# Feed-forward gate and up products: weights stationary with 256 tokens moving, against tokens stationary with 512 weight columns moving

## The chip, the core and the metric

The kernel runs on one core of a Trainium2 chip. Its five engines run side by side, each on its own instruction stream, and meet at semaphores: TensorE (PE) multiplies, VectorE (DVE) and ScalarE (ACT) do elementwise work, GpSimd (POOL) has next to nothing to do here, and SyncE (SP) issues nearly all DMAs. The metric is the device time of one execution in microseconds.

## What is computed

Two layers over 256 tokens of width 1024. Each layer is a feed-forward block, a token mixer (windowed attention, a gated linear recurrence and chunked gated linear attention) and a second feed-forward block, each behind an RMS norm that is modulated by a condition vector. The change is in the four feed-forward blocks alone:

```python
def swiglu(h, w_i, w_o):                       # h 256x1024, w_i 1024x5632, w_o 2816x1024
    a, g = jnp.split(h @ w_i, 2, axis=-1)      # a is "up", g is "gate"
    return (jax.nn.silu(g) * a) @ w_o
...
h = modulate(rms_norm(x, norm_g[l, 0]), sh1, sc1)
x = x + 0.5 * g1[:, None, :] * swiglu(h, w_ff_in[l, 0], w_ff_out[l, 0])
```

## The kernel before

**Three products for one.** All large products are made from rounded halves. A value v is split into a high part (v rounded to the type FP32R, on ScalarE) and a low part (v minus its high part, on VectorE), and a product of two such pairs is three matmuls: high by high, high by low, low by high. Activations lie transposed, features on the 128 partitions and the 256 tokens along the row (`h_hi`, `h_lo`, eight chunks of 128 features).

**Slabs.** Weights come in slabs of 1 MB (128x2048). SP loads slab p into one of RAW = 4 buffers as two DMAs of 512 KB (`load`, L337) once the low part of slab p-4 has been made. ScalarE's `hi` (L957, issued at L964) makes the high part into one of SPLIT = 3 buffers once TensorE has finished slab p-3, VectorE's `lo` (L1432, issued at L1438) the low part, and TensorE waits for the low part before it begins the slab. Every engine passes the slabs in the order of their numbers, which `ff_slabs` (L261) gives.

**A feed-forward block** has NF = 11 pieces of 256 hidden features. Each piece takes three slabs: gate (1024x256), up (1024x256) and down (256x1024). Gate and up are made by `product` (L494) through `slab_tile` (L482, matmuls at L490): the weights are stationary, 128x128 at a time, and the 256 tokens move, so that the result has the hidden features on the partitions. A slab is 2 column halves by 8 chunks by 3 matmuls, 48 in all, and fills one PSUM bank (bank 4 for gate, 5 for up). ScalarE takes the silu of bank 4 (128x512, L1033), VectorE multiplies it with bank 5 (L1551, into `t512b`), ScalarE and VectorE split the product into `hid_hi` and `hid_lo` (L1056, L1555), and `out_block` (L630) multiplies these, as moving operand, with the down slab: 48 matmuls with 256 columns moving, which add into banks 0 to 3 over all 11 pieces. TensorE's order is gate of piece j+1, down of piece j, up of piece j+1.

**The first pieces.** Piece 0 of three of the four blocks starts before the norm is known (`lead`, L611, 258 columns moving); its bias and scale come in later (L1542 to L1548). In the very first block it is made by `rows_halves` (L503, matmuls at L514 and L520), which follows the chunks of h as they become ready; the other three use that for the gate of piece 1.

**Other work in these stages.** VectorE also makes the condition's modulation vectors by halves of a block: `weigh` (L1319, L1329 and L1335, four passes over 128x512) and, for every second half, `fold_block` (L1340, L1346 and L1350). `FF_HALVES` says how many halves stand in which piece: two in pieces 1, 2, 7 and 8, one in 3 to 6. Their loads stand in SP's queue behind that of the slab after down of piece j-1 (`ada_after`, L310). At the end of a block follow the residual (L1502) and the next norm's lead.

**Forms met elsewhere.** The stages between the feed-forward blocks hold plain f32 matmuls (L752: 128x256, two records for one matmul), 128x128 transposes by TensorE (L698, L808), and in L680 a product with only 16 output columns, of which the stationary operand is 128x16 and 258 columns move.

Of the kernel before, what the change touches and what calls it, by code (L numbers as in the profile page):

```python
# [104 lines left out]
def build(nc, x, c, w_ada, b_ada, norm_g, w_ff_in, w_ff_out, w_in, qk_norm_g, attn_sinks, rel_bias,  # L105
# [3 lines left out]
    with ctx:  # L109
# [3 lines left out]
        def sem(name):  # L113
# [98 lines left out]
         sq_ready, ss_done, rstd_ready, hf_ready, hhi_ready, h_ready, silu_ready, hid_made, hid_hi_ready, hid_ready,  # L212
# [10 lines left out]
             "sq_ready ss_done rstd_ready hf_ready hhi_ready h_ready silu_ready hid_made hid_hi_ready hid_ready "  # L223
# [23 lines left out]

        def slab_rows(buf, slot):

            return buf[:, slot, :].rearrange("p (c n) -> p c n", c=2)  # L250
# [10 lines left out]
        def ff_slabs(l, f):  # L261

            k = SLABS * l + K_FF[f]
            gate_in = [k] + [k + 2 + 3 * j for j in range(NF - 1)]
            up_in = [k + 1] + [k + 4 + 3 * j for j in range(NF - 2)] + [k + 30]
            down = [k + 3 + 3 * j for j in range(NF - 2)] + [k + 31, k + 32]
            return gate_in, up_in, down
# [68 lines left out]
        def _(sp):  # L336
            def load(p, src, to=None, pair=False):  # L337
# [5 lines left out]
                if pair:  # L343
                    halves_of = [(to[:, :, g * P:(g + 1) * P], src[:, :, g, :]) for g in range(2)]
                else:
                    n = to.shape[1] // 2
                    halves_of = [(to[:, h * n:(h + 1) * n, :], src[:, h * n:(h + 1) * n, :]) for h in range(2)]
# [33 lines left out]
            for l in range(DEPTH):  # L381
# [15 lines left out]
                def ff(f):  # L397
                    gate_in, up_in, down = ff_slabs(l, f)

                    def block_in(p, base, j):  # L400
                        load(p, ffi_v[:, l, f, :, base + j * 256:base + (j + 1) * 256])

                    if l or f:
                        block_in(gate_in[0], FF, 0)
                    block_in(up_in[0], 0, 0)
                    for j in range(NF):
                        if j + 1 < NF:
                            block_in(gate_in[j + 1], FF, j + 1)
                        if j + 2 == NF:
                            block_in(up_in[j + 1], 0, j + 1)  # L410
                        load_rows(down[j], ffo_v[:, l, f, j, :, :])
                        if j + 2 < NF:
                            block_in(up_in[j + 1], 0, j + 1)
# [65 lines left out]
        def _(pe):  # L479
# [119 lines left out]
            for l in range(DEPTH):  # L599
# [26 lines left out]
                def ff(f, q):  # L626
                    gate_in, up_in, down = ff_slabs(l, f)
                    norm = 3 * l + q

                    def out_block(p, j, hid, final=False):  # L630
                        pe.wait_ge(lo_ready, p + 1)
                        pe.wait_ge(hid_ready, hid)
                        for t in range(C):
                            last = slab_tile(p, t, ps[:, t // 2, (t % 2) * T:(t % 2 + 1) * T],
                                             (hid_h[j % 2], hid_l[j % 2]), n=2, rows=True, clear=j == 0 and t % 2 == 0)
                            if final and t in (1, 3, 5):
                                last.then_inc(bank_done, 1)
# [6 lines left out]

                    if norm == 0:
                        pe.wait_ge(par_ready, 2)
                        pe.wait_ge(rstd_ready, 1)
                        rows_halves(gate_in[0], 4, 0)
                        product(up_in[0], 5, (h_hi, h_lo))
                    else:  # L650
                        lead(gate_in[0], 4, norm, *((3,) if q == 2 else (2, 3)))
                        lead(up_in[0], 6, norm)
                    for j in range(NF):
                        n = NF * (2 * l + f) + j
                        if j == 0 and norm:
                            pe.wait_ge(lead_scaled, norm)
                            rows_halves(gate_in[1], 4, norm)
                        elif j + 1 < NF:
                            pe.wait_ge(silu_ready, n + 1)
                            product(gate_in[j + 1], 4, (h_hi, h_lo))  # L660
                        if j == 8:
                            ada_group(*ff_groups(l, f)[0])
                        if j + 2 == NF:
                            if len(ff_groups(l, f)) > 1:
                                ada_group(*ff_groups(l, f)[1], s=4)
                            pe.wait_ge(hid_made, n + 1)
                            product(up_in[j + 1], 5, (h_hi, h_lo))
                        out_block(down[j], j, n + 1, final=j + 1 == NF)
                        if j + 2 < NF:
                            pe.wait_ge(hid_made, n + 1)  # L670
                            product(up_in[j + 1], 5, (h_hi, h_lo))
# [234 lines left out]
        def _(act):  # L906
# [47 lines left out]
            for l in range(DEPTH):  # L954
# [57 lines left out]
                def ff(e, q):  # L1012
                    gate_in, up_in, down = ff_slabs(l, e)
                    if l == 0 and e == 0:
                        hi(up_in[0])
                        pieces(q)
                    else:
                        if e == 0:
                            hi(gate_in[0])
                            hi(up_in[0])  # L1020
                            expand(q, 0, 1, 2, 3)
                        else:
                            shift_column(3 * l + q)
                            hi(gate_in[0])
                            expand(q, 0, 1)
                            hi(up_in[0])
                            expand(q, 2, 3)
                        norm(q, gate_in[1])
                        pieces(q, lead_silu=True)

                    def silu(p):
                        act.wait_ge(slab_done, p + 1)
                        f(t512a[:, :], ps[:, 4, :], ACT.Silu).then_inc(silu_ready, 1)  # L1033

                    if l == 0 and e == 0:
                        silu(gate_in[0])
                    for j in range(NF):
                        n = NF * (2 * l + e) + j
# [9 lines left out]
                        if j + 1 < NF and (j or l == e == 0):  # L1048
                            hi(gate_in[j + 1])
                        hi(up_in[j + 1] if j + 2 == NF else down[j])  # L1050
                        if j + 1 == NF and 3 * l + q + 1 < 3 * DEPTH:
                            shift_column(3 * l + q + 1)
                        act.wait_ge(hid_made, n + 1)
                        if j > 1:
                            act.wait_ge(slab_done, down[j - 2] + 1)
                        f(hid_h[j % 2], t512b[:, :].rearrange("p (a t) -> p a t", a=2), ACT.Copy).then_inc(hid_hi_ready, 1)  # L1056
                        if j + 1 < NF:
                            hi(down[j] if j + 2 == NF else up_in[j + 1])
                            silu(gate_in[j + 1])
# [239 lines left out]
        def _(dve):  # L1299
# [129 lines left out]
            for l in range(DEPTH):  # L1429
# [38 lines left out]
                def norm(q):  # L1468
# [4 lines left out]
                    for step in range(C + 2):  # L1473
                        if step == 3 and q != 1 and (l or q):
                            gate_in = ff_slabs(l, q // 2)[0]
                            dve.wait_ge(slab_done, gate_in[0] + 1)
# [29 lines left out]
                def ff(e, q):  # L1506
                    gate_in, up_in, down = ff_slabs(l, e)
                    following = 3 * l + q + 1
                    if l or e:
                        lo(gate_in[1])  # L1510
                    norm(q)
                    if l == 0 and e == 0:
                        lo(up_in[0])

                    for j in range(NF):
                        n = NF * (2 * l + e) + j
                        if l == 0 and e == 0:
# [6 lines left out]
                            if j == 8:  # L1524
                                lam_product()
# [370 lines left out]
```

## Time and profile before

| | |
|---|---|
| time, median of 3 runs | 1571.1 us (1570.97 to 1571.48) |
| profiled execution, first to last instruction (its span) | 1569.6 us |
| what the timed runs have around such a span | about 1.5 us |
| TensorE busy / weight loads / VectorE / ScalarE | 99% / 96% / 72% / 51% of the span |
| DMA | 333.5 MB, 212 GB/s in the mean |

Only the span of the profiled execution is recorded, so its own time is taken as that span and the 1.5 us around it. A row of a group of instructions gives line, engine, operation, the tiles written and read, the shape, the count, busy time, the mean length of one in ns, and the idle time just before them with what ended it. The length of one matmul is not what it costs in a row of them: they overlap, and the step from start to start is what counts.

### The profile page before, as it was taken

The page shows a single profiled execution, that of the slowest core. Times are in us where ns is not written, and L with a number is a line of the kernel's source. Part 1 is how long each engine was busy: PE and PEld are TensorE (multiplying, and loading weights), DVE is VectorE, ACT ScalarE, POOL GpSimd, SP SyncE. Part 2 cuts the span into 40 slices and gives each one's busy share as a digit, 9 for nine tenths or more (in the row PEclk, how much of TensorE's full clock was granted, in tenths as well). Part 3 has the DMA queues.
Part 4 walks back from the last instruction along what each step waited for, and adds up shares of the span by engine and source line. Part 5 has one row for each costly group of instructions (what it writes and reads, how often), then busy time and mean ns, then how long its engine had stood idle before and what let it go on. Part 6 is the DMA issues. An engine that isn't in the chain of part 4 may idle for free.

```text
span 1569.6 us, 29266 instructions
## 1 busy us (share of the span) xinstructions
PE 1548.2 (99%) x12591; PEld 1505.5 (96%) x12591; DVE 1133.6 (72%) x1533; ACT 801.0 (51%) x970; POOL 25.2 (2%) x29
## 2 busy tenths in 40 slices
PE   7999999999999999999999999999999999999998
PEld 6999999999999999999999999999999899999998
DVE  4597777898556988775877768769855588977444
ACT  2444336888446346433464333677855544453342
POOL 0000000000100000000000000000001000000000
PEclk9899999999999999999999999999999999999999
DMA  9879855554456885778558785554454589675451
GB/s 319 305 240 278 281 165 165 150 161 136 141 162 213 301 301 205 264 258 286 201 200 280 259 291 166 147 163 149 140 156 146 171 313 314 225 254 189 162 194 49
DMA packets 284001, 333.52 MB, mean 212 GB/s; under 512 B 13084, under 2 KB 235200, under 8 KB 283872
## 3 DMA queue, kind: packets, MB, share of 16 engines
q1 hardware_dynamic: 276112, 327.40, 63.0%
q10 hardware_dynamic: 7760, 4.26, 1.1%
q8 instruction: 99, 1.62, 0.4%
q14 instruction: 30, 0.25, 0.1%
HBM read 330.23 MB, written 1.38 MB: 211 GB/s over the span
## 4 chain that ended last, share of the span: by engine, by line
PE 86%; DVE 9%; ACT 2%; issue 1%; DMA 0%; SPq 0%; DVEq 0%; ACTq 0%
PE ps L490 73%; DVE w_lo L1438 3%; PE ps L837 3%; DVE scratch L1335 1%; PE ps L552 1%; ACT w_hi L964 1%; PE ps L752 1%; DVE hf L1482 1%; DVE h_lo L1487 1%; PE ps L620 1%; PE ps L553 1%; PE ps L698 1%; DVE xT L1502 1%; PE ps L799 1%; PE ps L514 1%
## 5 line engine op out<-in xcount | busy, mean ns | idle before, releaser
L490 PE MATMUL ps<-h_hi,w_hi 128*128 128x256 f32 x2336 | 666.1, 285 | 0.6 <-DVE w_lo L1438 0.6
L490 PE MATMUL ps<-h_lo,w_hi 128*128 128x256 f32 x2336 | 660.7, 283 | 0.0
L490 PE MATMUL ps<-h_hi,w_lo 128*128 128x256 f32 x2336 | 660.7, 283 | 0.0
L1438 DVE TENSOR_TENSOR w_lo<-raw,w_hi 128x2048 fp32r<-128x2048 f32 x237 | 541.4, 2286 | 124.9 <-ACT w_hi L964 124.9
L964 ACT ACTIVATE w_hi<-raw 128x2048 fp32r<-128x2048 f32 x237 | 452.1, 1910 | 207.0 <-PE ps L490 202.7
L490 PEld LDWEIGHTS ps<-h_hi,w_hi 128*128 128x128 f32 x2336 | 447.7, 192 | 8.7 <-issue 7.1
L490 PEld LDWEIGHTS ps<-h_lo,w_hi 128*128 128x128 f32 x2336 | 447.9, 192 | 0.5 <-issue 0.5
L490 PEld LDWEIGHTS ps<-h_hi,w_lo 128*128 128x128 f32 x2336 | 447.9, 192 | 0.0
L490 PE MATMUL ps<-xm_hi,w_hi 128*128 128x256 f32 x704 | 198.2, 282 | 0.0
L490 PE MATMUL ps<-xm_hi,w_lo 128*128 128x256 f32 x704 | 197.5, 281 | 0.0
L490 PE MATMUL ps<-xm_lo,w_hi 128*128 128x256 f32 x704 | 197.3, 280 | 0.0
L1335 DVE SCALAR_TENSOR_TENSOR scratch<-eyr,cond,scratch 128x512 f32<-128x512 f32 x240 | 180.4, 751 | 10.0 <-DMA eyr<-in_w_ada_dram 1.2
L1551 DVE TENSOR_TENSOR t512b<-t512a,ps 128x512 f32<-128x512 f32 x41 | 28.2, 687 | 151.0 <-issue 84.0
L490 PEld LDWEIGHTS ps<-xm_hi,w_hi 128*128 128x128 f32 x704 | 132.9, 189 | 0.0
L490 PEld LDWEIGHTS ps<-xm_lo,w_hi 128*128 128x128 f32 x704 | 132.7, 189 | 0.0
L490 PEld LDWEIGHTS ps<-xm_hi,w_lo 128*128 128x128 f32 x704 | 132.7, 188 | 0.0
L490 PE MATMUL ps<-hid_hi,w_hi 128*128 128x256 f32 x384 | 109.2, 284 | 1.0 <-DVE hid_lo L1555 1.0
L490 PE MATMUL ps<-hid_hi,w_lo 128*128 128x256 f32 x384 | 108.2, 282 | 0.0
L490 PE MATMUL ps<-hid_lo,w_hi 128*128 128x256 f32 x384 | 108.2, 282 | 0.0
L490 PEld LDWEIGHTS ps<-hid_hi,w_hi 128*128 128x128 f32 x384 | 72.4, 189 | 1.6 <-DVE w_lo L1438 1.3
L1033 ACT ACTIVATE t512a<-ps 128x512 f32<-128x512 f32 x41 | 24.6, 600 | 95.0 <-PE ps L490 92.8
L490 PEld LDWEIGHTS ps<-hid_lo,w_hi 128*128 128x128 f32 x384 | 72.3, 188 | 0.1
(269 smaller groups left out, 1816.2 us busy)
## 6 DMA issues: line engine op xcount, KB each, us to landing
raw<-in_w_ff_in_dram SPq DMA_DIRECT2D x176, 512.0 KB, 4.7
eyr<-in_w_ada_dram SPq DMA_DIRECT2D x144, 512.0 KB, 6.9
raw<-in_w_in_dram SPq DMA_DIRECT2D x100, 512.0 KB, 4.7
raw<-in_w_ff_out_dram SPq DMA_DIRECT2D x88, 512.0 KB, 4.6
raw<-in_w_gate_dram SPq DMA_DIRECT2D x48, 512.0 KB, 4.6
raw<-in_w_branch_dram SPq DMA_DIRECT2D x48, 512.0 KB, 4.5
raw<-in_w_out_dram SPq DMA_DIRECT2D x16, 512.0 KB, 5.5
rgw<-in_rg_w_dram ACTq DMA_DIRECT2D x16, 128.0 KB, 2.2
```

The source lines that it names most:

```text
L490: last = mm(outs, a, b[:, cc, :], start=clear and cc == 0 and q == 0, stop=cc == n - 1 and q == 2, skip_group_check=True)
L514: mm(ps[:, bank, t * T:(t + 1) * T], w_of[b][:, cc, t * P:(t + 1) * P], h_hi[:, cc, :], start=cc == 0 and b == 0 and t == 0, stop=False, s ...
L552: mm(to, ada_raw(2 * b + 1)[:, cc, cols], cond[:, 4 + cc:5 + cc], start=cc == 0, stop=False)
L553: last = mm(to, acc[:, cols], ones[:, 0:1], start=not direct, stop=True)
L620: last = mm(ps[:, first_bank + t, 0:T + 2], a, b[:, cc, :], start=cc == 0 and q == 0, stop=cc == C - 1 and q == 2, skip_group_check=True)
L698: last = nc.tensor.transpose(ps[:, 4 + hh, b * P:(b + 1) * P], pr[:, hh, b * P:(b + 1) * P], ident[:, :])
L837: last = mm(ps[:, 1, m * T:(m + 1) * T], a, b, start=cc == 0 and q == 0, stop=cc == C - 1 and q == 2)
L964: f(w_hi[:, p % SPLIT, :], raw[:, p % RAW, :], ACT.Copy).then_inc(hi_ready, 1)
L1033: f(t512a[:, :], ps[:, 4, :], ACT.Silu).then_inc(silu_ready, 1)
L1335: ins = stt(acc, w[:, cc, :], by, acc, ALU.mult, ALU.add)
L1438: tt(w_lo[:, p % SPLIT, :], raw[:, p % RAW, :], w_hi[:, p % SPLIT, :].bitcast(F32), ALU.subtract).then_inc(lo_ready, 1)
L1551: tt(t512b[:, :], t512a[:, :], ps[:, 5, :], ALU.mult).then_inc(hid_made, 1)
```

## The change

Pieces 1 to 10 of each block no longer have a gate slab and an up slab. They have a "first" and a "second" slab, each with four of the eight chunks, and in each chunk 256 gate columns and 256 up columns side by side (`slab_both`). The tokens are stationary (128x128 of `h_hi` or `h_lo`) and 512 weight columns move; each half m of 128 tokens has a bank of its own, with gate in columns 0 to 255 and up in 256 to 511. The hidden piece now comes out with tokens on the partitions, so TensorE turns it back with four 128x128 transposes into bank 6 (`turn`), and ScalarE and VectorE split it from there. Silu and product are made for each half of the tokens by itself, 128x256 each, and each half is turned as it is ready. TensorE's order is now first and second slab of piece j (with the turns of piece j-1 inside the first), then down of piece j-1. Piece 0 and the down products keep their form. The halves of `weigh` stand after the low part of the first and of the second slab.

```diff
         def ff_slabs(l, f):
-            gate_in = [k] + [k + 2 + 3 * j for j in range(NF - 1)]
-            up_in = [k + 1] + [k + 4 + 3 * j for j in range(NF - 2)] + [k + 30]
-            down = [k + 3 + 3 * j for j in range(NF - 2)] + [k + 31, k + 32]
+            first = [k] + [k + 2 + 3 * j for j in range(NF - 1)]
+            second = [p + 1 for p in first]
+            down = [k + 4 + 3 * j for j in range(NF - 1)] + [k + 32]
+        def ff_banks(l, f, j):
+            return (2, 3) if l == f == 0 and j == 1 else (4, 5)
...
+                if both is not None:
+                    to = slab_both(raw, slot)
+                    halves_of = [(to[:, :, g * 256:(g + 1) * 256], src[:, :, at:at + 256]) for g, at in enumerate(both)]
...
+                    for j in range(1, NF):
+                        for half, p in enumerate((first[j], second[j])):
+                            load(p, ffi_v[:, l, f, 4 * half:4 * half + 4, :], both=(FF + j * 256, j * 256))
+                        load_rows(down[j - 1], ffo_v[:, l, f, j - 1, :, :])
...
+                    def turn(j, m):
+                        pe.wait_ge(hid_made, ff_half(l, f, j, m))
+                        for c in range(2):
+                            last = nc.tensor.transpose(ps[:, 6, c * T + m * P:c * T + (m + 1) * P],
+                                                       t512b[:, (2 * m + c) * P:(2 * m + c + 1) * P], ident[:, :])
+                        if m:
+                            last.then_inc(hid_turned, 1)
...
                         for t in range(C):
...
+                            if j + 2 == NF and t in (3, 5):
+                                turn(j + 1, (t - 3) // 2)
...
+                    def row_products(p, half, cc, m, bank, qs):
+                        k = 4 * half + cc
+                        high, low = [b[:, k, m * P:(m + 1) * P] for b in (h_hi, h_lo)]
+                        w = [slab_both(b, p % SPLIT)[:, cc, :] for b in (w_hi, w_lo)]
+                        for q in qs:
+                            last = mm(ps[:, bank, :], (high, high, low)[q], w[(0, 1, 0)[q]], start=k == 0 and q == 0,
+                                      stop=k == C - 1 and q == 2, skip_group_check=True)
+                        return last
...
+                    for j in range(1, NF):
+                        if j == 1:
+                            rows_by_chunks(first[1], 0, banks)
+                            rows_by_chunks(second[1], 1, banks)
+                        else:
+                            pe.wait_ge(lo_ready, first[j] + 1)
+                            for m in range(2):
+                                turn(j - 1, m)
+                                for cc in range(4):
+                                    last = row_products(first[j], 0, cc, m, banks[m], range(3))
+                            last.then_inc(slab_done, 1)
...
+                            pe.wait_ge(lo_ready, second[j] + 1)
+                            for m in range(2):
+                                for cc in range(4):
+                                    last = row_products(second[j], 1, cc, m, banks[m], range(3))
+                                if m == 0:
+                                    last.then_inc(rows_done, 1)
+                            last.then_inc(slab_done, 1)
+                        out_block(j - 1)
+                    out_block(NF - 1, final=True)
...
ScalarE
-                        f(t512a[:, :], ps[:, 4, :], ACT.Silu).then_inc(silu_ready, 1)
+                            f(t512a[:, m * T:(m + 1) * T], ps[:, banks[m], 0:256], ACT.Silu).then_inc(silu_ready, 1)
...
+                            hi(first[j + 1])
+                            silu(j)
+                            hi(second[j + 1])
+                            hi(down[j])
...
+                        act.wait_ge(hid_turned, (NF - 1) * (2 * l + e) + j)
+                        hid_high(j, ps[:, 6, :])
...
VectorE
+                            lo(first[j + 1])
+                            for a in halves_now[0:1]:
+                                weigh_half(a)
...
+                        for m in range(2):
+                            dve.wait_ge(silu_ready, ff_half(l, e, j, m))
+                            tt(t512b[:, m * T:(m + 1) * T], t512a[:, m * T:(m + 1) * T], ps[:, banks[m], 256:512],
+                               ALU.mult).then_inc(hid_made, 1)
...
+                            lo(second[j + 1])
+                            for a in halves_now[1:]:
+                                weigh_half(a)
+                            lo(down[j])
+                        hid_low(j, ps[:, 6, :])
```

## Rows read from the trace of the kernel before

**Rows 1.** The page: each engine's busy time, share of the span and instruction count.

```profile
PE 1548.2 (99%) x12591; PEld 1505.5 (96%) x12591; DVE 1133.6 (72%) x1533; ACT 801.0 (51%) x970; POOL 25.2 (2%) x29
```

**Rows 2.** Chain that ended last, in order of time: start, length, engine, line, count.

```profile
54.68 149.25 PE ps L490 x1248
...
631.32 137.76 PE ps L490 x1152
```

**Rows 3.** Window: engines' busy time, clock share, DMA share, GB/s; PE's waits in it.

```profile
631.00:769.00 138.00, 137.68 (x1154) 137.71 (x1154) 100.57 (x92) 53.94 (x40) 0.00 (x0) 1.00 0.76 262
...
PE ps L490 <- DVE hid_lo L1555: 0.5, 1, 0.5
```

**Rows 4.** Timeline, PE (start, length): first and last of 96 matmuls of gate and up.

```profile
71.95 0.28 PE L490 MATMUL ps<-h_hi,w_hi 128*128 128x256 f32 x1
...
83.34 0.28 PE L490 MATMUL ps<-h_hi,w_lo 128*128 128x256 f32 x1
```

**Rows 5.** Timeline, PE, first and last of 9 matmuls early on; the window's clock share, 0.50.

```profile
47.75 0.41 PE L514 MATMUL ps<-h_hi,w_lo 128*128 128x256 f32 x1
...
49.46 0.41 PE L514 MATMUL ps<-h_hi,w_lo 128*128 128x256 f32 x1
...
47.70:49.60 1.90, 1.90 (x11) 0.50 1.05 406
```

**Rows 6.** Timeline, PE: first and last of 24 matmuls of L680; its weight loads' group.

```profile
248.63 0.28 PE L680 MATMUL ps<-xm_hi,w_hi 128*16 128x258 f32 x1
...
251.34 0.28 PE L680 MATMUL ps<-xm_hi,w_lo 128*16 128x258 f32 x1
...
L680 PEld LDWEIGHTS ps<-xm_hi,w_hi 128*16 128x16 f32 x16 | 1.5, 95 | 0.3
```

**Rows 7.** Group of the weight loads of L490.

```profile
L490 PEld LDWEIGHTS ps<-h_lo,w_hi 128*128 128x128 f32 x2336 | 447.9, 192 | 0.5 <-issue 0.5
```

**Rows 8.** Timeline and group: plain f32 matmuls of L752.

```profile
274.17 1.89 PE L752 MATMUL ps<-scratch,rgw 128*128 128x256 f32 x8
...
L752 PE MATMUL ps<-scratch,rgw 128*128 128x256 f32 x64 | 15.1, 379 | 0.0
```

**Rows 9.** Timeline, PE: four transposes (L808) between FP32R matmuls.

```profile
500.22 0.28 PE L490 MATMUL ps<-h_hi,w_lo 128*128 128x256 f32 x1
500.34 0.60 PE L808 MATMUL ps<-ident,t512a 128*128 128x128 f32 x4
...
500.89 0.28 PE L490 MATMUL ps<-xm_lo,w_hi 128*128 128x256 f32 x1
```

**Rows 10.** Groups of ScalarE (ACT) and VectorE (DVE).

```profile
L964 ACT ACTIVATE w_hi<-raw 128x2048 fp32r<-128x2048 f32 x237 | 452.1, 1910 | 207.0 <-PE ps L490 202.7 <-issue 1.6 <-PE ps L534 1.5
L1228 ACT ACTIVATE t512a<-ps 128x256 f32<-128x256 f32 x16 | 6.0, 382 | 44.1 <-PE ps L799 44.1
L1056 ACT ACTIVATE hid_hi<-t512b 128x512 fp32r<-128x512 f32 x24 | 15.2, 633 | 84.4 <-DVE t512b L1551 83.1 <-DVE t512b L1548 1.4
...
L1438 DVE TENSOR_TENSOR w_lo<-raw,w_hi 128x2048 fp32r<-128x2048 f32 x237 | 541.4, 2286 | 124.9 <-ACT w_hi L964 124.9
L1502 DVE SCALAR_TENSOR_TENSOR xT<-ps,gcol,xT 128x256 f32<-128x256 f32 x48 | 20.8, 479 | 11.4 <-PE ps L490 11.1
L1555 DVE TENSOR_TENSOR hid_lo<-t512b,hid_hi 128x512 fp32r<-128x512 f32 x24 | 16.5, 686 | 2.8 <-ACT hid_hi L1056 2.8
L1335 DVE SCALAR_TENSOR_TENSOR scratch<-eyr,cond,scratch 128x512 f32<-128x512 f32 x240 | 180.4, 751 | 10.0 <-DMA eyr<-in_w_ada_dram 1.2
```

**Rows 11.** Timeline at the start of a block: PE, then DVE.

```profile
629.95 0.88 PE L520 MATMUL ps<-h_lo,w_hi 128*128 128x256 f32 x6
631.32 0.36 PE L490 MATMUL ps<-hid_hi,w_hi 128*128 128x256 f32 x1 [0.49 <-DVE hid_lo L1555]
...
628.28 2.29 DVE L1438 TENSOR_TENSOR w_lo<-raw,w_hi 128x2048 fp32r<-128x2048 f32 x1
630.48 0.69 DVE L1555 TENSOR_TENSOR hid_lo<-t512b,hid_hi 128x512 fp32r<-128x512 f32 x1
```

**Rows 12.** DMA issues: count, KB each, median us from issue to landing.

```profile
raw<-in_w_ff_in_dram SPq DMA_DIRECT2D x176, 512.0 KB, 4.7
```

More of the change, by code:

```diff
@@ L336, in _, with load @@
         def _(sp):
[L337 removed]
+            def load(p, src, to=None, pair=False, both=None):
                 if p >= RAW:
@@ L1506, in ff, with hid_low, weigh_half @@
                 def ff(e, q):
-                    gate_in, up_in, down = ff_slabs(l, e)
-                    following = 3 * l + q + 1
+                    first, second, down = ff_slabs(l, e)
+                    n0, following = NF * (2 * l + e), 3 * l + q + 1
                     if l or e:
-                        lo(gate_in[1])
+                        lo(first[1])
                     norm(q)
                     if l == 0 and e == 0:
-                        lo(up_in[0])
-                    for j in range(NF):
-                        n = NF * (2 * l + e) + j
+                        lo(second[0])
+                        lo(first[1])
+                    def hid_low(j, source):
+                        dve.wait_ge(hid_hi_ready, n0 + j + 1)
+                        tt(hid_l[j % 2], source.rearrange("p (a t) -> p a t", a=2), hid_h[j % 2].bitcast(F32),
+                           ALU.subtract).then_inc(hid_ready, 1)
+                    def weigh_half(a):
+                        weigh(a, ff_ada(l, e)[0])
+                        if a % 2:
+                            fold_block(a, ff_ada(l, e)[0])
+                    dve.wait_ge(silu_ready, ff_half(l, e, 0))
+                    dve.wait_ge(slab_done, second[0] + 1)
+                    if l or e:
+                        cp(lead_bias[:, 2:4], ps[:, 6:8, T])
+                        steps.did(tt(t512b[:, :].rearrange("p (a t) -> p a t", a=2), ps[:, 6:8, 0:T],
+                                     rstd[:, 0:T].unsqueeze(1).broadcast_to((P, 2, T)), ALU.mult))
+                        steps.wait()
+                        for t in range(2):
+                            half = slice(t * T, (t + 1) * T)
+                            last = stt(t512b[:, half], t512b[:, half], lead_bias[:, 2 + t:3 + t], t512a[:, half], ALU.add, ALU.mult)
+                        last.then_inc(hid_made, 1)
+                    else:
+                        tt(t512b[:, :], t512a[:, :], ps[:, 5, :], ALU.mult).then_inc(hid_made, 1)
+                    lo(second[1])
+                    hid_low(0, t512b[:, :])
+                    lo(down[0])
+                    for j in range(1, NF):
                         if l == 0 and e == 0:
```

179 lines of the change are left out of this document (79 added, 100 removed).

## The prediction

> **What bounds the kernel now.** I read the page first, then the chain that ended last, then one steady stretch of a feed-forward block with windows and waits, and only then single steps of TensorE. TensorE has matmuls under way for 99% of the span, VectorE is at 72%, ScalarE at 51% [rows 1]. In the chain the feed-forward blocks are long pieces of nothing but L490: 1152 matmuls in 137.76 us, 0.1196 us each [rows 2]. In that stretch the clock share is 1.00 (2.4 GHz), and TensorE's only listed wait is 0.5 us at its start [rows 3]. So a feed-forward block costs what TensorE's matmuls cost from start to start; there is no wait in the steady part that handing on half the tokens could remove. The question is the price of one matmul with 512 columns against two with 256.
>
> **The step of a matmul.** The 96 matmuls of one up and one gate slab start 11.39 us apart over 95 steps: 119.9 ns [rows 4]. At half clock (share 0.50, 1.2 GHz) the same form steps 1.71 us / 8 = 213.8 ns, which is one column per cycle (256 / 1.2 = 213.3) [rows 5]. At 2.4 GHz the 256 columns would take 106.7 ns; 13.2 ns are left over. What does that remainder belong to? In L680 the weight load is 128x16 and is recorded at 95 ns against 192 [rows 6, 7], yet 24 matmuls with 258 columns step 2.71 us / 23 = 117.8 ns [rows 6]: 10.3 ns are left over even there, so a wide load explains some 3 ns at most. The plain f32 matmuls of L752 take two cycles a column, 512 for 256; eight records in 1.89 us, the last one 0.379 long, step 215.9 ns [rows 8], 2.6 over 213.3. So the large remainder appears where columns go through at one per cycle. It can be paid once per matmul or grow with the columns. I take once per matmul: the down products, also 256 columns, step (137.76 - 768 x 0.1199) / 384 = 118.9 ns [rows 2, 4], a little less with another operand, and what changes with the operand and not with the columns looks like a cost of starting.
>
> **The change, part by part.**
> - Removed: in pieces 1 to 10 of four blocks, 40 x 96 = 3840 matmuls of 119.9 ns, 460.4 us [rows 4]. Added: 40 x 48 = 1920 with 512 columns. Bounds for one: 215.9 ns below (the 512-cycle records, [rows 8]) and 239.8 above (twice 119.9); no row has a cost that grows faster than the columns. Taken: 213.3 + 13.2 = 226.5 ns. The gain is 1920 x 13.3 ns = 25.5 us; between the bounds it is 45.9 to 0.
> - Added on TensorE: 4 transposes in each of 40 pieces, 160. From the last matmul before four of them to the second one after lie 0.67 us; without two ordinary steps, 0.43 us for four [rows 9]. So 0.1075 each, 17.2 us, all on TensorE and so all on the path. The switch between the two kinds lies in that 0.43. The Trainium skill ("TensorE: Matmul & The Clock Gate", Part 4: PE-mode transpose) gives about 275 ns for a 128x128 transpose in one kernel's context, which speaks against this change: by it the transposes would cost 44 us and the sum would end near 1591. The trace does not agree for a row of them, as the 0.43 us shows.
> - Silu and product of half the tokens at a time: a ScalarE read of 128x256 from PSUM takes 0.38 us, a VectorE operation on 128x256 from PSUM 0.48 [rows 10]. They are free, since behind the second slab stand 48 down matmuls, 5.7 us, before TensorE wants the first turned half; 0.38 + 0.48 and two hand-overs of some 0.1 us need about 1.1. Without that cover they would cost this 1.1 us in each of 40 pieces.
> - The split of the turned piece (0.63 and 0.69 us, [rows 10]) can begin only in the middle of the next first slab, and the low part of the next down slab (2.29) stands ahead of it on VectorE. What waits for it is the down product, behind another 12 + 24 matmuls, 8.2 us. Free, too.
> - Moved on VectorE: a half of `weigh` now stands ahead of the products. In a piece with two halves VectorE has 3 x 2.29 for low parts, 8 x 0.75 for the halves, two passes of the fold at 0.75 at most, 0.96 for the products and 0.69 for the split: 16.0 us, in a piece of 48 x 0.2265 + 0.43 + 5.7 = 17.0 us. It fits, with 1 us of room.
> - Loads: the same bytes, the same 512 KB pieces; 1 KB runs as before. A slab is asked for once the low part of the slab four places before it is made, about a piece and a third ahead of its use, against 4.7 us to land [rows 12]. SP's queue gets the loads of the modulation halves after the first slab; each half is used a piece later. The DMA share is 0.76 at 262 GB/s [rows 3]. Nothing.
> - The end of a block: the turns of the last piece stand inside the down product of piece 9, the second after three quarters of it. Behind it stand 12 matmuls, 1.4 us; the transposes' own length (0.28), the split (0.63 + 0.69) and three hand-overs make 2.0. So about 0.5 us of wait in each block: 2.0 us, between 0 and 4.
> - The start of three blocks: TensorE waits 0.49 us for the low part of the first hidden piece, behind a low part that began at 628.28 [rows 11]. Now that place on VectorE holds the second slab's low part, which TensorE wants first, after 24 x 0.2265 = 5.4 us of the first slab instead of 5.8. I count 0.3 us of wait instead of 0.5 to 0.65: -0.5 us in all, between -1.5 and 0.
>
> The sum: -25.5 + 17.2 + 2.0 - 0.5 = -6.8 us. The profiled execution has 1569.6 us of span and about 1.5 around it, which is the median, 1571.1; so 1564.3, rounded to 1564.
>
> **The rivals.**
> - Load-bound: a step of 512 columns costs no more than the 512-cycle records, 215.9 ns. For it speaks that those records have weight loads as long as the FP32R ones and show next to no remainder, and that at half clock, where 256 columns also take 213 ns, the remainder is gone [rows 5, 8]. Against it stands L680, whose short load did not remove it [rows 6]. Time: -45.9 + 17.2 + 1.5 = -27.2, so 1544. The Trainium skill (same page, Back-to-back issue gap) has 262 cycles for 256 columns and 518 for 512, an estimate of 215.8 ns for the wide form and so this same time; the trace disagrees with it at 256 columns (119.9 ns against 109.2).
> - Column-bound, the slower side: the operand is fed at a rate a little below one column per cycle, and the remainder grows with the columns. Its place is the moving operand of every FP32R matmul. If only L680's 10.3 ns grow, a step is 213.3 + 20.6 + 2.9 = 236.8 ns: -5.8 + 17.2 + 1.5 = +12.9, so 1584; if all of it does, 239.8 ns and +18.7, so 1590. It decides from a step of 230.1 ns on, where 1920 steps no longer pay 18.7 us of turns and ends. For it: the remainder stands only where a column is fed per cycle. Against it: the operand's place moved it (118.9 against 119.9).
> - VectorE late: 16.0 of 17.0 us is tight, and 14 pieces have two halves. If gaps between VectorE's operations brought the low part of a slab 1 us late in each, the sum would turn to +7, so 1578. Against it: VectorE is idle for 27% of the stretch [rows 3], and the products it is behind with have 4 us of room.
>
> **How the numbers follow.** Chances: once per matmul 0.50, load-bound 0.20, column-bound 0.23, VectorE late 0.07. The likeliest gives 1564; its own range, for a step of 222 to 230 ns, is 1556 to 1571. About 0.2%, 3.1 us, is what a measurement of this kernel can tell from no change; that is a step between 228.5 and 231.7 ns. Faster by more: 0.44 of the first case and all of the load-bound, 0.64. Within: 0.10, from the edges of the first and third case and mild delays. Slower: 0.26. The range goes from 1542 (load-bound) to 1584 (the lower end of column-bound); what lies outside is the upper half of column-bound and little else.
>
> **What the profile would show.** Right: steps of 226 ns between matmuls of 128x512 in the two slabs, transposes at about 108 ns, no waits of TensorE in pieces 2 to 9, a wait of about 0.5 us for the low part of the hidden piece ahead of the last down product, clock share 1.00. Wrong: steps of 216 or of 237 and more; a wait for a slab's low part or for a turned half in each piece; VectorE at over 95% in the pieces with two halves.

## The result, and the profile after

The changed kernel takes 1569.07 us (median of 20 runs, 1566.29 to 1570.23), the kernel before, run beside it, 1571.01 (20 runs). The ratio is 0.9987, with a 95% interval from 0.9981 to 0.9993: 1.9 us faster, where 6.8 were forecast, and less than the 0.2% that the prediction set as its bound. The profiled span is 1567.8 us.

The stretch ahead of the first feed-forward block took between 43.9 and 48.0 us in the traces below, whatever the kernel (last section), so differences between traces are counted from there: from the start of the first product of the first block to the start of TensorE's last instruction. That is 1517.21 us before and 1515.47 after, -1.74. There is one trace of each kernel. Neither chance nor the clock makes up differences of this size: the mixing stages, from the last norm sum ahead of one to the first behind it, take 358.82 to 358.85 us in the six traces in which nothing reaches them late, and the first 96 products take 13.30 us to within 0.02 in all eleven. These begin at half clock, for 0.5 to 3.1 us, but a wait for a low part in their middle takes up the difference.

The page's busy line, to be read against [rows 1]:

```profile
PE 1545.6 (99%) x10831; PEld 1421.7 (91%) x10831; DVE 1136.9 (73%) x1573; ACT 808.8 (52%) x1010; POOL 25.2 (2%) x29
```

TensorE has 1760 instructions fewer (3840 products gone, 1920 and 160 turns new) and is as busy as ever. Its weight loads lost 84 us of busy time, and that bought next to nothing, since they lay beside the matmuls.

The chain that ended last, one piece of a block and the eighth after it (start, length, engine, line, count), and the same stretch as [rows 3] as a window:

```profile
636.30 5.76 PE ps L498 x48
642.28 2.77 PE ps L673 x12
645.27 8.19 PE ps L673 x36
653.46 5.66 PE ps L498 x48
...
773.27 5.76 PE ps L498 x48
```

```profile
631.00:769.00 138.00, 138.00 (x808) 121.96 (x807) 108.27 (x110) 56.70 (x49) 0.00 (x0) 1.00 0.80 267
```

A piece goes from one down slab to the next, here 653.46 - 636.30 = 17.16 us; eight take 773.27 - 636.30 = 136.97 us. Before, eight pieces are the 1152 matmuls in 137.76 us [rows 2], which the turns of L642 now cut up. In L673 36 products take 8.19 us, 227.5 ns each. The clock share is still 1.00, and VectorE went from 100.57 to 108.27 us in this window, 78% of it: it is not the bound.

One row of wide products behind a pair of turns (timeline of TensorE, start and length):

```profile
764.47 0.39 PE L673 MATMUL ps<-w_hi,h_lo 128*128 128x512 f32 x1
764.70 0.38 PE L642 MATMUL ps<-ident,t512b 128*128 128x128 f32 x2
764.84 0.48 PE L673 MATMUL ps<-w_hi,h_hi 128*128 128x512 f32 x1
765.15 0.39 PE L673 MATMUL ps<-w_lo,h_hi 128*128 128x512 f32 x1
765.38 0.40 PE L673 MATMUL ps<-w_hi,h_lo 128*128 128x512 f32 x1
765.62 0.39 PE L673 MATMUL ps<-w_hi,h_hi 128*128 128x512 f32 x1
765.85 0.40 PE L673 MATMUL ps<-w_lo,h_hi 128*128 128x512 f32 x1
766.08 0.39 PE L673 MATMUL ps<-w_hi,h_lo 128*128 128x512 f32 x1
...
766.99 0.39 PE L673 MATMUL ps<-w_hi,h_hi 128*128 128x512 f32 x1
767.22 0.39 PE L673 MATMUL ps<-w_lo,h_hi 128*128 128x512 f32 x1
767.45 0.39 PE L673 MATMUL ps<-w_hi,h_lo 128*128 128x512 f32 x1
```

The turns start 108 ns apart, the first product follows after 28, and the second product another 314 ns later, 87 more than a steady step. In the median over the 72 rows behind a pair of turns the next steps are 231, 236, 228, 232 and 231 ns, then 227 to the end: 23 ns are lost besides the turns. The mean of all wide steps that no wait stretches is 227.8 ns, that of the steady ones 226.7.

TensorE's waits over the whole run (total, times, longest), first the kernel before, then the changed one:

```profile
...
PE ps L607 <- ACT hf L988: 2.3, 4, 0.9
PE ps L567 <- DVE mod L1359: 1.8, 3, 0.6
PE ps L490 <- DVE hid_lo L1555: 1.0, 2, 0.5
```

```profile
PE ps L615 <- ACT hf L1044: 3.5, 7, 0.9
...
PE ps L498 <- DVE w_lo L1509: 1.6, 2, 0.8
...
PE ps L673 <- DVE w_lo L1509: 0.5, 1, 0.5
```

Two things were not in the forecast. TensorE now waits for the squares (hf) in the norm sums behind each of three blocks, and the wait for the modulation columns ahead of L567 is gone. The first has its cause at the end of a block (timeline, the second block; rows of all engines):

```profile
791.46 0.75 DVE L1636 TENSOR_TENSOR t512b<-t512a,ps 128x256 f32<-128x256 f32 x2
...
793.36 0.38 PE L642 MATMUL ps<-ident,t512b 128*128 128x128 f32 x2
...
795.01 0.38 PE L642 MATMUL ps<-ident,t512b 128*128 128x128 f32 x2
...
795.43 0.60 ACT L1103 ACTIVATE hid_hi<-ps 128x512 fp32r<-128x512 f32 x1 [4.21 <-PE ps L642]
...
795.93 3.71 ACT L1020 ACTIVATE w_hi<-raw 128x2048 fp32r<-128x2048 f32 x2
...
796.06 0.69 DVE L1588 TENSOR_TENSOR hid_lo<-ps,hid_hi 128x512 fp32r<-128x512 f32 x1 [3.85 <-ACT hid_hi L1103]
...
796.90 0.36 PE L498 MATMUL ps<-hid_hi,w_hi 128*128 128x256 f32 x1
...
797.87 2.29 DVE L1509 TENSOR_TENSOR w_lo<-raw,w_hi 128x2048 fp32r<-128x2048 f32 x1 [1.11 <-ACT w_hi L1020]
...
800.08 1.65 DVE L1572 SCALAR_TENSOR_TENSOR xT<-ps,gcol,xT 128x256 f32<-128x256 f32 x4
...
800.98 0.63 ACT L1044 ACTIVATE hf<-xT 128x512 f32<-128x512 f32 x1 [1.34 <-DVE xT L1572]
...
801.66 1.13 PE L615 MATMUL ps<-hf,ones 128*128 128x256 f32 x4 [0.26 <-ACT hf L1044]
```

The halves of the last piece are ready at 792.21, but they are turned at 793.36 and 795.01. ScalarE and VectorE stand idle for 4.21 and 3.85 us, split the turned piece, and only then the first slab of the next stage. VectorE's part of that runs until 800.16. The first two tiles of the last down slab were done at about 798.3 (twelve steps from 796.90), so the residual starts some 1.7 us late, and squares and sums with it.

### The profile page after: what moved, and what is told of

Its sections match the earlier page's. It is cut to its first block, busy times and chain, and to the rows that moved or that the text cites. A ratio compares the mean times of both kernels' runs of the same rounds, so it can differ in the third digit from the quotient of the medians.

```text
span 1567.8 us, 25750 instructions
## 1 busy us (share of the span) xinstructions
PE 1545.6 (99%) x10831; PEld 1421.7 (91%) x10831; DVE 1136.9 (73%) x1573; ACT 808.8 (52%) x1010; POOL 25.2 (2%) x29
## 3 DMA queue, kind: packets, MB, share of 16 engines
HBM read 330.23 MB, written 1.38 MB: 212 GB/s over the span
## 4 chain that ended last, share of the span: by engine, by line
PE 84%; DVE 10%; ACT 3%; issue 1%; DMA 0%; SPq 0%; DVEq 0%; ACTq 0%
PE ps L498 45%; PE ps L673 27%; DVE w_lo L1509 4%; PE ps L893 3%; ACT w_hi L1020 1%; DVE hf L1552 1%; DVE scratch L1406 1%; DVE h_lo L1557 1%; PE ps L642 1%; PE ps L560 1%; PE ps L808 1%; DVE xT L1572 1%; ACT xm_hi L1046 1%; PE ps L754 1%; PE ps L561 1%
## 5 line engine op out<-in xcount | busy, mean ns | idle before, releaser
L498 PE MATMUL ps<-h_hi,w_hi 128*128 128x256 f32 x1104 | 317.4, 288 | 1.7 <-DVE w_lo L1509 1.6
L498 PE MATMUL ps<-h_lo,w_hi 128*128 128x256 f32 x1104 | 312.2, 283 | 0.0
L498 PE MATMUL ps<-h_hi,w_lo 128*128 128x256 f32 x1104 | 312.2, 283 | 0.0
L673 PE MATMUL ps<-w_hi,h_hi 128*128 128x512 f32 x640 | 256.6, 401 | 0.6 <-DVE w_lo L1509 0.5
L673 PE MATMUL ps<-w_lo,h_hi 128*128 128x512 f32 x640 | 249.8, 390 | 0.0
L673 PE MATMUL ps<-w_hi,h_lo 128*128 128x512 f32 x640 | 243.4, 391 | 0.0
L498 PEld LDWEIGHTS ps<-h_hi,w_hi 128*128 128x128 f32 x1104 | 211.4, 192 | 9.8 <-issue 7.1
L498 PEld LDWEIGHTS ps<-h_lo,w_hi 128*128 128x128 f32 x1104 | 211.6, 192 | 0.5 <-issue 0.5
L498 PEld LDWEIGHTS ps<-h_hi,w_lo 128*128 128x128 f32 x1104 | 211.5, 192 | 0.0
L673 PEld LDWEIGHTS ps<-w_hi,h_lo 128*128 128x128 f32 x640 | 120.2, 188 | 25.5
L673 PEld LDWEIGHTS ps<-w_hi,h_hi 128*128 128x128 f32 x640 | 120.3, 188 | 24.2 <-DVE w_lo L1509 1.9
L673 PEld LDWEIGHTS ps<-w_lo,h_hi 128*128 128x128 f32 x640 | 120.5, 188 | 22.6
```

The lines of the kernel that those rows point to most:

```text
L498: last = mm(outs, a, b[:, cc, :], start=clear and cc == 0 and q == 0, stop=cc == n - 1 and q == 2, skip_group_check=True)
L673: last = mm(ps[:, bank, :], (high, high, low)[q], w[(0, 1, 0)[q]], start=k == 0 and q == 0, stop=k == C - 1 and q == 2, skip_group_check=True)
```

## The experiments

Nine kernels; the ratio is to the kernel before, run beside each, and the last column is the difference in the stretch of the trace defined above.

| kernel | ratio, 95% interval | trace, us | against the changed kernel |
|---|---|---|---|
| changed | 0.9987 (0.9981 to 0.9993) | 1515.47 | |
| e1_halves | 1.0125 (1.0109 to 1.0140) | 1535.86 | +20.4 |
| e2b_no_turns | 0.9903 (0.9890 to 0.9915) | 1501.20 | -14.3 |
| e8_turns_together | 0.9982 (0.9974 to 0.9991) | 1514.62 | -0.85 |
| e3_slab_ahead | 0.9967 (0.9955 to 0.9978) | 1511.06 | -4.4 |
| e4_turn_early | 0.9962 (0.9950 to 0.9975) | 1510.82 | -4.65 |
| e5_both | 0.9947 (0.9936 to 0.9959) | 1509.56 | -5.9 |
| e9_three | 0.9956 (0.9943 to 0.9968) | 1509.02 | -6.45 |
| e10_four | 0.9950 (0.9936 to 0.9964) | 1508.55 | -6.9 |
| e6_columns_ahead (from the kernel before) | 0.9986 (0.9978 to 0.9995) | 1514.64 | -2.6 against before |

**e1_halves: the width alone.**

```diff
-    last = mm(ps[:, bank, :], (high, high, low)[q], w[(0, 1, 0)[q]], start=k == 0 and q == 0, ...
+    for g in range(2):
+        last = mm(ps[:, bank, g * T:(g + 1) * T], (high, high, low)[q], w[(0, 1, 0)[q]][:, g * T:(g + 1) * T],
+                  start=k == 0 and q == 0 and g == 0, ...
```

Expected: 

> Only the width of the moving operand goes back: each 512-column product of the gate and up rows becomes two of 256 columns with the same stationary 128 tokens, with everything else of the changed kernel as it is. Theory (width is worth what it was taken for): a 256-column step costs 119.9 ns and a 512-column one 227.8 in the mean, so 1,920 x (2 x 119.9 - 227.8) = +23.0 us on the changed kernel, about 1592 us. Rival (the wide products gave less than the sum said, and that is where the gain went): the difference is under 10 us, below 1579 us.

Each half is a matmul with a weight load of its own, so the weight loads double with the products. Measured: +20.4 us by the trace, and by the ratios 1.0125 - 0.9987 = 1.38% of 1571, +21.7. So the wide products do pay, a little less than 23.0. The row behind a pair of turns shows where the rest went (two products to a line here):

```profile
756.02 0.38 PE L642 MATMUL ps<-ident,t512b 128*128 128x128 f32 x2
756.16 0.48 PE L674 MATMUL ps<-w_hi,h_hi 128*128 128x256 f32 x2
756.48 0.40 PE L674 MATMUL ps<-w_lo,h_hi 128*128 128x256 f32 x2
756.72 0.40 PE L674 MATMUL ps<-w_hi,h_lo 128*128 128x256 f32 x2
756.96 0.40 PE L674 MATMUL ps<-w_hi,h_hi 128*128 128x256 f32 x2
```

Behind the first pair of products every pair takes 0.24 us from the start. In medians the steps after the turns are 201, 118, 118, 120 ns: the restart costs 81, and nothing is lost after it. The slower first steps are seen in the wide form alone.

**e2b_no_turns: the price of the transposes.**

```diff
-    for c in range(2):
-        last = nc.tensor.transpose(ps[:, 6, ...], t512b[...], ident[:, :])
-    if m: last.then_inc(hid_turned, 1)
...
+    if m and cc == 0: last.then_inc(hid_turned, 1)      # in the row of wide products
+    elif j + 2 == NF and t == 6: last.then_inc(hid_turned, 1)   # last piece, where the turns stood behind t = 5
...
-    hid_high(j, ps[:, 6, :]);  hid_low(j, ps[:, 6, :])
+    hid_high(j, t512b[:, :]);  hid_low(j, t512b[:, :])
+    dve.wait_ge(hid_ready, n0 + j)                      # ahead of the products of piece j
```

Expected: 

> The 160 transposes are left out; the hidden values are split as they lie, tokens on the partitions, so the down products multiply the wrong layout and the output is not the reference's. TensorE still waits for the hidden values where it did, and VectorE waits for its last split of them before it writes them anew. Theory (transposes cost more than the 17.2 us of the forecast, by the slower steps that follow each switch): 80 pairs x (224 + 23 ns) = 19.8 us, about 1549 us. Rival 1 (they cost just the 17.2 us, 107.5 ns each): 1552 us, and the first steps of a row of wide products are as slow as in the changed kernel, since the switch of widths is still there. Rival 2 (they fill waits that would be there anyway): less than 10 us, above 1559 us.

Measured: -14.3 us, between rival 1 and rival 2, and at first sight less than the forecast's own 17.2. But two waits grew in this run (TensorE's waits):

```profile
PE ps L498 <- DVE hid_lo L1587: 3.3, 4, 0.8
...
PE ps L575 <- DVE mod L1429: 0.7, 3, 0.2
```

The step to the last down slab takes 4.46 us in the four blocks together instead of 1.47, since the split of the last piece now waits for one tile more; the steps around the modulation products take 4.02 instead of 2.67. Without these 4.3 us the transposes are worth 18.6, by this sum. The slow first steps were still there, now behind the down products: 232, 233, 236, 224, 231, 236, 228, 233, 231 in the median, 41 ns over nine steady steps. So it is not the turn that makes them slow. Nor is a narrower product ahead of the row needed for it, or enough: the changed kernel's trace has slow steps behind a wait inside a row of wide products, and none behind 64-column modulation products:

```profile
750.40 0.33 PE L575 MATMUL ps<-scratch,fold 128*128 128x64 f32 x2
750.54 0.48 PE L673 MATMUL ps<-w_hi,h_hi 128*128 128x512 f32 x1
750.86 0.39 PE L673 MATMUL ps<-w_lo,h_hi 128*128 128x512 f32 x1
751.09 0.39 PE L673 MATMUL ps<-w_hi,h_lo 128*128 128x512 f32 x1
...
824.22 0.50 PE L673 MATMUL ps<-w_hi,h_hi 128*128 128x512 f32 x1 [0.45 <-DVE w_lo L1509]
824.56 0.40 PE L673 MATMUL ps<-w_lo,h_hi 128*128 128x512 f32 x1
824.80 0.40 PE L673 MATMUL ps<-w_hi,h_hi 128*128 128x512 f32 x1
```

Behind the wait the steps are 341, 240, 235, 233, 236, 224, 231, 236, 228, 233, 231 ns; behind the modulation products 318, then 227, 227. Of the seven such pairs ahead of wide products three, all of 32 columns, are followed by slow steps, and four (three of 64 columns, one of 32) are not.

**e8_turns_together: one switch instead of two.**

```diff
-    for m in range(2):
-        turn(j - 1, m)
+    turn(j - 1, 0); turn(j - 1, 1)
+    for m in range(2):
```

Expected: 

> Both pairs of turns of a piece stand ahead of its next row of wide products, where the second pair stood in the middle of it; the number of turns is the same. Theory (each switch from wide products to turns and back costs about 23 ns of slower steps besides the turns): one switch less in 36 pieces is -0.8 us, and the settling steps in the middle of a row are gone from the trace; 1567.5 to 1569 us. Rival 1 (the slow steps belong to the 4 turns, not to the switch): the slow steps after the one switch get as many as the two together, 0 us. Rival 2 (the second pair now waits for its hidden values, which are ready 0.3 us after the first's): slower by 36 x 0.1 to 0.3 us = 4 to 11 us.

Measured: -0.85 us by the trace, as the theory had it; behind the one switch five slow steps, 232, 232, 229, 229, 228, and none in the middle of the row. By time it is not told from the changed kernel (the intervals overlap).

**e3_slab_ahead, e4_turn_early, e5_both: the end of a block.** The first moves the next slab's split, on ScalarE and on VectorE, the second the turns of the last piece, the third does both. The lines at the old places of the split are left out here.

```diff
     # ScalarE, last piece, behind its silu               (e3, e5)
+    hi(down[j] + 1)
     act.wait_ge(hid_turned, ...); hid_high(j, ps[:, 6, :])
...
     # VectorE, last piece                                 (e3, e5)
+    lo(down[j] + 1)
     hid_low(j, ps[:, 6, :])
...
     # TensorE, next to last down slab                     (e4, e5)
-    if j + 2 == NF and t in (3, 5): turn(j + 1, (t - 3) // 2)
+    if j + 2 == NF and t in (2, 3): turn(j + 1, (t - 2) // 1)
```

Expected of the first: 

> At the end of a feed-forward block the split of the slab that follows its last down slab is moved ahead of the split of the last hidden piece, on ScalarE and on VectorE. Theory (this split, standing behind the hidden piece, makes the residual and the squares late and is what the norm sums and the next stage wait for): the sums' waits of about 0.5 us x 3 go and the two mixing stages get their 0.86 us back, 1.66 + 1.7 = -3.3 us, about 1565.7 us. Rival 1 (the residual is late by the down products that it waits for, whatever stands ahead): within 0.7 us of the changed kernel. Rival 2 (the hidden split then stands behind the slab and the last down slab waits longer, 4 x 0.3 to 1 us): slower by 1 to 4 us.

Expected of the second: 

> The two turns of the last piece stand behind the third and fourth tile of the next to last down slab, where they stood behind the fourth and sixth. Theory: the wait of 0.43 us ahead of the last down slab goes in each of the 4 blocks, -1.7 us; ScalarE and VectorE are then free for the next slab 1.3 us earlier, which takes 0 to 3.3 us of the loss behind the last down slab with it: 1564 to 1567.5 us, and if only the wait goes 1567.4 us. Rival (the turns then wait for the hidden values themselves, and the wait only moves): within 0.5 us of the changed kernel.

Expected of both: 

> The edits of the two runs before together: the next slab's split ahead of that of the last hidden piece, and its turns two tiles earlier. Theory (the wait ahead of the last down slab, 0.25 us x 4 by the profile of the run with the split ahead, and what the mixing stages still lose, 0.49 us x 2 by the profile of the run with the early turns, are separate): 1 us below either run alone, 0.9955 of the kernel before. Rival (VectorE's split of the slab, 2.3 us, ends about 0.15 us before the hidden split must begin, so the last down slab waits again): no faster than the run with the early turns, or slower by up to 1 us.

Measured: -4.4, -4.65 and -5.9 us. The first takes back more than the 3.3 expected and the second lies near the upper end of its range; most of it is the same loss, reached in two ways: either edit lets the next slab's split be done when the residual's tiles are. The run with both, at the same place (all engines):

```profile
792.00 2.29 DVE L1509 TENSOR_TENSOR w_lo<-raw,w_hi 128x2048 fp32r<-128x2048 f32 x1 [0.84 <-ACT w_hi L1020]
...
792.53 0.38 PE L642 MATMUL ps<-ident,t512b 128*128 128x128 f32 x2
...
792.95 0.60 ACT L1102 ACTIVATE hid_hi<-ps 128x512 fp32r<-128x512 f32 x1 [0.98 <-PE ps L642]
...
794.20 0.68 DVE L1588 TENSOR_TENSOR hid_lo<-ps,hid_hi 128x512 fp32r<-128x512 f32 x1
...
797.20 0.88 DVE L1572 SCALAR_TENSOR_TENSOR xT<-ps,gcol,xT 128x256 f32<-128x256 f32 x2 [2.32 <-PE ps L498]
...
798.12 0.63 ACT L1044 ACTIVATE hf<-xT 128x512 f32<-128x512 f32 x1 [0.36 <-DVE xT L1572]
```

VectorE now waits 2.32 us for the down products and not they for it, and its list of TensorE's waits has the squares at 2.3 us in four waits, as before the change. Summed step by step over the four blocks, in us:

| | before | changed | e3 | e4 | e5 |
|---|---|---|---|---|---|
| steps to the last down slab (4) | 0.47 | 1.47 | 1.47 | 0.47 | 0.47 |
| steps in and around the norm sums (3 blocks) | 4.77 | 6.74 | 4.77 | 4.77 | 4.77 |
| the two mixing stages | 767.71 | 769.40 | 767.69 | 768.67 | 767.69 |

The last down slab's late start cost 1.0 us, the late residual 1.97 in the sums and 1.70 in the mixing stages, which begin with the slab that was split late. With 0.7 at the start of the third block, which follows a block directly, and some tenths in the down rows (0.3 of them the restart behind the four late starts), that makes the 5.9.

**e6_columns_ahead: the gain that was not foreseen,** in the kernel before.

```diff
+    if j == 9: ada_columns(*ff_groups(l, e)[0])
     if j + 2 == NF: lo(down[j])
-    if j == 9: ada_columns(*ff_groups(l, e)[0])
```

Expected: 

> The kernel before with one edit: in the last piece but one VectorE copies the modulation columns ahead of the split of the down slab, where it copied them behind it. Theory (TensorE's wait of 0.76 us ahead of the second group of modulation products, three times, stood behind that split, and the change took it away by its new order; that is the gain that the forecast did not have): -2.3 us, 1568.7 us on the kernel before. Rival (the down slab's split, late by the copies, makes the down products wait for as much): within 0.6 us of the kernel before.

Measured: -2.6 us by the trace, ratio 0.9986. TensorE's waits in this run, those of the blocks (1.0 us of the w_lo line is the wait in the middle of the first 96 products, which takes up the clock's difference):

```profile
...
PE ps L607 <- ACT hf L988: 2.3, 4, 0.9
PE ps L490 <- DVE w_lo L1438: 1.6, 3, 1.0
PE ps L490 <- DVE hid_lo L1555: 1.0, 2, 0.5
```

L567 is no longer among them, and the steps around its products sum to 1.81 us instead of 4.32. In e1, which has the changed kernel's order with narrow products, they are 1.81 as well, so that order takes the same wait away.

**e9_three and e10_four: the version to keep.** e9 is e5 with the turns together (both of the last piece behind the fourth tile of the next to last down slab); e10 adds one move on VectorE:

```diff
+    lo(second[1])
     steps.wait()
     for t in range(2): ... last = stt(t512b[:, half], ...)
     last.then_inc(hid_made, 1)
-    lo(second[1])
```

Expected of e9: 

> Three edits on the changed kernel: the next slab's split ahead of that of the last hidden piece, the turns of the last piece both behind the fourth tile of the next to last down slab, and in all other pieces both pairs of turns ahead of the row of wide products. Theory (the three are separate): the run with the first two gave 0.9947 of the kernel before, the turns together 0.8 us by their profile, so 0.994 (9 us below the kernel before). Rival (with both turns behind the fourth tile the hidden split ends later than the last down slab needs it): a wait of 0.1 to 0.5 us in each of 4 blocks comes back, 0.995 to 0.996.

Expected of e10: 

> The run with three edits and a fourth: at the start of a block VectorE splits the second slab of the first piece ahead of the two products that make the first hidden piece. Theory (TensorE waits for this split 0.23 us, and takes 0.11 us more to start again, in blocks 1 to 3, and VectorE can begin it 0.3 us earlier): -0.3 us x 3, 0.9935 of the kernel before, and the gap of 454 ns at the start of a block becomes 227. Rival (the first hidden piece, 2 us later, makes the first down slab late): the gap moves to the first down product, 0 us or slower by 1 to 3 us.

Measured: by the trace each is 0.5 us shorter than the one it builds on, less than the 0.8 and 0.9 expected. The steps to the last down slab stay at 0.47 us in e9, so its rival fell. At the start of the second and fourth block two steps of some 460 and 340 ns in e9 became a steady one and one of 271 and 276 in e10, so its theory holds in kind. By time e5, e9 and e10 can't be told apart. All three beat both kernels: 0.5% below the kernel before.

## Why the prediction was wrong

The main balance (wide products against turns) was right in kind; the sum was too high in the gain by 5 us. That the change came out faster at all was luck: 2.5 us of it come from the modulation columns, which no step of the forecast had. Beside the kernel before with that one edit (e6, 1514.64 us) the changed kernel (1515.47) is 0.8 us slower by the traces. Step by step:

- **The step of a wide matmul** was taken at 226.5 ns, and a steady one is 226.7: 13.4 ns over 213.3, as the narrow step has 13.2 over 106.7, once per matmul. The load-bound rival (215.9) and the column-bound one (236.8 and more) fell with that. The Trainium skill ("TensorE: Matmul & The Clock Gate", Back-to-back issue gap) has 518 cycles for 512 columns, as the gap of a single matmul by itself, an estimate of 215.8 ns; the trace does not agree, with 226.7.
- **The gain from it was too large**: the forecast multiplied the steady step by 1920 and had 25.5 us; e1 gave 20.4. This is the first term that failed in size. The slower first steps of each row make 1920 x (227.8 - 226.7) = 2.1 us of that, and the down rows are 0.9 longer in the changed kernel than in e1; the restart behind a pair of turns is 6 ns dearer in front of a wide product and the 4 ns that a narrow row gains after it are missing, in 72 rows 0.7. That leaves some 1.4 us: 0.4 are the steady step (226.7 for 226.5, 1920 times), and 0.9 are waits at the starts of blocks 2 to 4, where two steps each exceed the steady one by 1.40 us in all in the changed kernel and by 0.54 in e1.
- **The transposes** were taken at 17.2 us. Beside narrow products, in e1, a pair puts in 110 + 28 + 81 - 4 = 215 ns, 72 of them with 8 among down products at some 218 make 17.2: the row of four [rows 9] had told it. Beside wide products they are worth 18.6 (e2b). Of the difference 0.7 is the dearer restart already counted above; the slow steps are hardly in it, as e2b keeps 41 ns of them in each piece, where the changed kernel has twice 23. The rest was not separated. The Trainium skill ("TensorE: Matmul & The Clock Gate", Part 4: PE-mode transpose) has 275 ns for a transpose, by estimate 44 us for 160; the trace does not agree as to the price, with 108 ns from one turn to the next.
- **Silu and products by halves, weigh, the loads**: free, as said. No wait of the steady pieces stands in the list, and VectorE is at 78% of the window. In a piece with two halves it is busy for up to 15.2 of 17.1 us (e.g. from 636.30 to 653.42), below the 95% that the forecast took for a sign of lateness.
- **The end of a block is the step that failed in kind.** Its own term, 0.5 us of wait four times, was there and half as large: the step to the last down slab is 0.37 us instead of 0.12, 1.0 us in all. But the prediction let the late split end with the down product that waits for it. Behind the split on both engines stands the next slab's split, behind that the residual, the squares, the sums and the next stage. That is 4.9 us more, beyond the upper bound of 4, and e5 takes all of it back.
- **The start of a block** was forecast at -0.5. The two steps that a wait makes longer at each of the three starts are 1.71 us over the steady step before and 1.40 in the changed kernel, -0.3. Of the 1.40, 0.7 stand in the third block, since the slabs that were split late reach into it; without that, which e5 counts among the ends, it is -1.0.
- **"Moved on VectorE" named only what was moved ahead.** That the new order also lets the copies of the modulation columns end ahead of the products that wait for them was missed: in the second block the copies end at 784.60 and the products start at 784.80, where before the products waited for them. What that is worth, -2.5 us, e6 shows (4.32 to 1.81 in the steps around these products). e6 gets there in another way: its copies go ahead of a low part of 2.29 us, while in the changed kernel they still stand behind one, which ends 1.4 us ahead of the products.

One after the other, from the kernel before: +17.2 for turns, +5.9 for ends, -1.0 for starts, -2.5 for columns and -20.4 for the width are -0.8; the trace has -1.7. The 0.9 us between the two are a loss that this sum has twice: the waits at the starts that are longer in the changed kernel than in e1 stand in the starts and the ends, and again in the width.

## What to carry to other kernels

When a step that two other engines hand on is moved later, follow those engines' lists past the consumer that you have in mind to the end of the stage: what stands behind it is late by as much. Price a wider matmul by rows of the length that it will run in, with the switches in it, and not by the steady step times the count. And a change of order that moves the time little may be a loss and a gain: here two moves that have nothing to do with the width were worth more than the change.

## What was not expected of the hardware

A row of 512-column products reached its steady step only after five to nine matmuls, 23 ns over in all behind a pair of turns and 41 behind down products, while 256-column rows behind the same turns lost nothing after the restart. What makes them slow was not found. It is not the turns (e2b), and a narrower product ahead is neither needed nor enough: the steps are slow behind a wait among wide products (824.22) too, and steady at once behind four of seven pairs of modulation products (750.40). The clock share is 1.00 there.

The stretch ahead of the first block took 43.9 us in the traces of three kernels (e4, e6, e10) and 46.3 to 48.0 in the others, the kernels before and after among them. Two windows of its last part, of e4 and of the changed kernel (the third figure from the right is TensorE's granted clock share):

```profile
40.00:50.00 10.00, 10.00 (x61) 8.53 (x61) 7.86 (x21) 5.14 (x9) 0.00 (x0) 0.75 0.40 154
```

```profile
40.00:50.00 10.00, 10.00 (x43) 8.53 (x44) 4.69 (x15) 2.76 (x6) 0.00 (x0) 0.51 0.46 173
```

In both TensorE is busy throughout, but in the changed kernel's trace the share is that of half clock (1.2 GHz) all along, in e4's it lies midway between the two levels. Other windows of this stretch differ too, and how much of the 3 us each makes was not worked out. No edit touches this stretch, and its scatter is larger than what the change was worth.
